# Query tiles of the first half turned by DMA instead of by matmuls, the pre-norm scale row first in the load queue, the second query weights issued two tiles sooner

## The chip, the cores and the metric

The kernel runs on eight cores of one Trainium2 chip, as one program. Each core takes 2048 of the 16384 rows of the sequence (and 128 rows ahead of them, for the window of the attention), and no core talks to another. The metric is the time of the slowest core in microseconds; less is better. On each core there are five engines with their own instruction queues: TensorE (PE: matmuls and transposes by a matmul with the identity), VectorE (DVE), ScalarE (ACT), GpSimd (POOL) and SyncE (SP, which issues DMAs). They meet in semaphores.

## The reference

One layer of a trunk that mixes attention and a convolution; `x` is 16384 x 2048, float32:

```
h = rms_norm(x, pre_norm_g)
p = h @ w_in + b_in
q, k, v, g_attn, glu_val, glu_gate, g_conv = split(p)
q, k = rope(q), rope(k)              # first 16 of 64 dims of each head
attn = window_attention(q, k, v, sinks) * silu(g_attn)   # 16 q heads, 2 kv heads, 128 keys
conv = conformer_conv(glu_val, glu_gate) * silu(g_conv)  # 31 taps, layer norm, pointwise
x = x + rms_norm(concat(attn, conv) @ w_out + b_out, post_norm_g)
```

`q` has 1024 columns, `k` and `v` 128 each, all others 1024.

## The kernel before

**Halves and stages.** A core works through two halves of 1024 rows (`superblock(s)`, s = 0 and 1), in tiles of 128 rows. In each half: the pre-norm and the transposes that put the channels of x on the partitions (`XT0`), the projections to k and v (`L785`), to the first 512 columns of q (`L650` in the first half, two halves of 256 columns a tile) and to the second 512 (`L667`, one tile at a time), the gate of the attention (`L905`), a long stage with the GLU, the convolution and the attention side by side, and last the pointwise matmul and the output projection (`L1282`), in whose time the second half's x is normed. Weights come by DMAs that POOL issues (they change float32 to bfloat16 on the way), in pieces of up to 2 MB into two slots of 16 KB a partition; x and constants come by DMAs that SP issues.

**The order by hand.** For the first half the work up to the second q projection is written out by hand in the string `SEQ_A`: a list of steps, each a letter group and a number n of a tile (n = 8 is the halo tile). The list fixes for every engine the order of its own instructions; the semaphores do the rest. The steps that matter here:

- `SQ.n`: ACT squares the x tile and takes the root. `N.n`: DVE norms it (`L539`), and SP is given the load of a later x tile (n + 5, so only for n up to 3). `B.n`: 16 transposes on TensorE (`L758`). `Ea.n`, `Eb.n`: their evictions, half on ACT (`L769`), half on DVE (`L771`).
- `KV.n`, `K1` to `K3`, `KT.n`, `KE.n`: projection to k and v (`L785`), bias and rope, transposes of k (`L816`) and their eviction by ACT.
- `QA.n`, `QB.n`: the two half projections of q (`L650`). `QF.n`: DVE adds the bias (`L837`). `QR.n`: POOL does the rope into a bfloat16 buffer `qb` (`L603` to `L614`); there are two such buffers. After `QR.5` POOL issues the load of the second q weights (`wload(w_in, 512)`, called wq1 below). `QT.n`: four transposes on TensorE (`L852`). `QE.n`: ACT copies them from PSUM to `MIX` (`L859`).

PSUM has eight banks, kept in a list `free`: a step takes the first of it and gives it back after the eviction. All engines work in order, so a step that waits holds what is behind it on its engine.

**After SEQ_A.** A loop over j = 1 to 8 projects a tile to the second 512 columns of q (`q_a`, `L667`; it takes the banks in turn), DVE adds the bias (`L670`) and does the rope into `qb`, and one tile later `q_b` makes four transposes (`L680`) and an eviction by ACT (`L683`) into `MIX`. Ahead of the loop POOL issues the load of the first gate weights (wga0), which go to the slot that `QB.7` has read last. `MIX` is first read by the scores of the attention (`L1036`), after the gate stage.

**The start.** SP issues x tile 0, row 0 of the pre-norm scale (8 KB, `grow`), positions, constants (`cpack`), and further x tiles. POOL's weight loads wait for x tile 0. Eight small matmuls (`L729`) copy the scale row to all partitions; DVE takes them from PSUM (`L734`), in its queue behind the rope tables, which need `cpack`.

The attention already uses a DMA that transposes: its probabilities (128 x 1024, bfloat16) are turned by a DMA that SP issues with `transpose=True` (`att_d`).

## Time and profile before

| | us |
|---|---|
| median of 3 runs (lowest, highest) | 1069.67 (1068.65, 1072.57) |
| the profiled execution | 1069.46 |
| its span on the slowest core, core 6 | 1067.9 |
| spans of the even cores 0, 2, 4, 6 | 1066.2, 1066.6, 1067.3, 1067.9 |
| spans of the odd cores 1, 3, 5, 7 | 1057.1, 1059.0, 1058.5, 1060.0 |
| TensorE busy | 1018.0 (95%) |
| VectorE, ScalarE, GpSimd busy | 544.9, 411.6, 212.7 |

A span runs from a core's first instruction to its last; the time of the execution has 1.56 us more around it. A line of a timeline begins with the start and the length in us, then engine, line of the code, operation, what is written and read, and how many instructions are merged; in brackets stands the idle time of the engine ahead of it and who ended it. The granted clock is a share of TensorE's full speed. Where nothing else is said, rows are of core 6.

### The profile page before, as it was taken

To read this page: it belongs to the slowest core of one execution; us is meant where nothing else is said; L and a number is where in the kernel's file an instruction comes from. 1 tells how busy PE (TensorE), PEld (TensorE's weight loads), DVE (VectorE), ACT (ScalarE), POOL (GpSimd) and SP (SyncE) were. 2 spreads that over 40 slices of the span, in tenths; PEclk is the share of its full clock that TensorE was granted. 3 is DMA by queue.
4 is the path that set the end of the run, shared out by engine and by line. 5 is a ranking of instruction groups with operands and counts; after the bars stand their busy time and mean duration, and the time that the engine had idled before them with its cause. 6 is when DMAs were issued, how large, how long until landed. Compare 5 with 4: busy or idle time off the path is not lost.

```text
span 1067.9 us, 17416 instructions; the slowest of 8 cores (1057.1 to 1067.9 us)
## 1 busy us (share of the span) xinstructions
PE 1018.0 (95%) x6746; PEld 540.1 (51%) x6746; DVE 544.9 (51%) x921; ACT 411.6 (39%) x1015; POOL 212.7 (20%) x216
## 2 busy tenths in 40 slices
PE   4888999899999999999999999989999999999996
PEld 2775444555555444444544644455555544444443
DVE  5464400467777375347636650045787738533334
ACT  4451221556565444044411212156566545302111
POOL 1180000124554500000000000022454450000000
PEclk9998999899999999999999999999999999999999
DMA  8928133759799789979499303356979976993434
GB/s 223 227 79 149 31 73 75 169 107 207 160 196 228 151 199 149 187 214 222 86 169 183 79 1 80 79 128 152 209 171 200 189 194 159 183 167 57 79 70 110
DMA packets 59698, 154.59 MB, mean 145 GB/s; under 512 B 36977, under 2 KB 37361, under 8 KB 49265
## 3 DMA queue, kind: packets, MB, share of 16 engines
q0 software_dynamic: 8928, 80.74, 41.9%
q1 hardware_dynamic: 50690, 72.75, 25.9%
q8 instruction: 54, 0.88, 0.3%
q14 instruction: 26, 0.21, 0.1%
HBM read 188.99 MB, written 36.83 MB: 211 GB/s over the span
## 4 chain that ended last, share of the span: by engine, by line
PE 63%; DVE 14%; ACT 9%; DMA 8%; issue 3%; POOL 2%; SPq 0%; ACTq 0%; DVEq 0%; POOLq 0%
PE psum L1282 16%; PE psum L1163 10%; PE psum L905 10%; ACT arena L1063 6%; PE psum L667 5%; DMA arena<-x_ext 4%; PE psum L950 4%; PE psum L960 3%; DVE arena L1050 3%; PE psum L1251 3%; DVE psum L1042 2%; DMA arena<-w_out 2%; PE psum L663 2%; DMA arena<-w_in 2%; DVE arena L1088 1%
## 5 line engine op out<-in xcount | busy, mean ns | idle before, releaser
L1282 PE MATMUL psum<-arena 128*128 128x512 bf16 x960 | 208.8, 379 | 0.0
L1282 PEld LDWEIGHTS psum<-arena 128*128 128x128 bf16 x960 | 93.6, 98 | 111.4
L950 PE MATMUL psum<-arena 128*128 128x352 bf16 (+1 forms) x768 | 124.9, 317 | 0.0
L960 PE MATMUL psum<-arena 128*128 128x352 bf16 (+1 forms) x768 | 121.1, 311 | 0.0
L1063 ACT ACTIVATE arena<-psum,arena 128x128 f32<-128x128 f32 x256 | 94.1, 368 | 55.9 <-DVE arena L1053 37.9
L1163 PE MATMUL psum<-arena 128*128 128x512 bf16 x512 | 111.5, 379 | 0.9 <-ACT arena L1011 0.9
L905 PE MATMUL psum<-arena 128*128 128x512 bf16 x512 | 111.2, 379 | 0.0
L950 PEld LDWEIGHTS psum<-arena 128*128 128x128 bf16 x768 | 73.8, 100 | 43.9 <-issue 7.0
L1042 DVE COPY_PREDICATED psum<-arena,psum 128x1024 f32<-128x1024 uint16 x32 | 38.7, 1210 | 110.1 <-PE psum L1036 110.1
L960 PEld LDWEIGHTS psum<-arena 128*128 128x128 bf16 x768 | 75.4, 98 | 38.1
L1300 ACT ACTIVATE arena<-arena 128x2048 bf16<-128x2048 f32 x15 | 28.6, 1909 | 152.2 <-DVE arena L1285 152.2
L1077 POOL TENSOR_TENSOR arena<-arena 128x1024 bf16<-128x1024 f32 x32 | 60.5, 1891 | 115.3 <-DVE arena L1076 115.3
L1163 PEld LDWEIGHTS psum<-arena 128*128 128x128 bf16 x512 | 49.7, 98 | 62.5 <-issue 3.4
L1285 DVE TENSOR_TENSOR arena<-psum,arena 128x512 f32<-128x512 f32 x60 | 41.4, 690 | 76.7 <-PE psum L1282 66.0
L905 PEld LDWEIGHTS psum<-arena 128*128 128x128 bf16 x512 | 49.9, 98 | 59.5
L968 DVE SCALAR_TENSOR_TENSOR arena<-arena 128x352 bf16<-128x352 f32 (+1 forms) x48 | 25.0, 520 | 99.5 <-ACT arena L963 99.5
L152 POOL DMA_DIRECT2D arena<-w_in x33 | 18.5, 569 | 245.5 <-PE psum L905 108.9
L667 PE MATMUL psum<-arena 128*128 128x512 bf16 x256 | 60.5, 391 | 3.8 <-DMA arena<-w_in 3.8
L1004 PE MATMUL psum<-arena 128*32 128x512 bf16 x1024 | 58.4, 379 | 0.0
L1251 PE MATMUL psum<-arena 128*128 128x512 bf16 x256 | 55.6, 379 | 0.0
L527 ACT ACTIVATE arena<-arena 128x2048 bf16<-128x2048 f32 x17 | 32.5, 1913 | 58.7 <-DMA arena<-x_ext 58.7
L152 POOL DMA_DIRECT2D out<-arena x15 | 13.1, 871 | 200.0 <-DVE arena L1285 110.6
(146 smaller groups left out, 1299.2 us busy)
## 6 DMA issues: line engine op xcount, KB each, us to landing
arena<-w_in POOLq DMA_DIRECT2D x12, 2048.0 KB, 13.4
arena<-x_ext SPq DMA_DIRECT2D x18, 1024.0 KB, 13.9
arena<-w_in POOLq DMA_DIRECT2D x15, 1024.0 KB, 9.6
out<-arena POOLq DMA_DIRECT2D x15, 1024.0 KB, 8.9
arena<-w_out POOLq DMA_DIRECT2D x6, 2048.0 KB, 19.8
scr<-arena SPq DMA_DIRECT2D x16, 264.0 KB, 3.1
arena<-scr SPq DMA_DIRECT2D x16, 264.0 KB, 4.6
arena<-scr SPq DMA_DIRECT2D x16, 263.8 KB, 5.6
```

The lines of the kernel that those rows point to most:

```text
L667: cx.op('pe', lambda e, k=k: e.matmul(out=bank[b], lhsT=xv[:, k, c0:c0 + 128], rhs=wq.ap[:, k, :], start=(k == 0), stop=(k == 15)), R=[wq, ...
L905: cx.op('pe', lambda e, k=k, b=b, c0=c0, c=c: e.matmul(out=bank[b], lhsT=wga[c // 4].ap[:, k, (c % 4) * 128:(c % 4 + 1) * 128], rhs=xv[:, ...
L950: cx.op('pe', lambda e, k=k: e.matmul(out=bank[bv][:, 0:n], lhsT=wbuf.ap[:, k, o:o + 128], rhs=xv[:, k, st:st + n], start=(k == 0), stop=( ...
L960: cx.op('pe', lambda e, k=k: e.matmul(out=bank[bg][:, 0:n], lhsT=wbuf.ap[:, k, o + 128:o + 256], rhs=xv[:, k, st:st + n], start=(k == 0), ...
L1004: cx.op('pe', lambda e, m=m, g=g, o=o: e.matmul(out=bank[by][32 * g:32 * (g + 1), :], lhsT=dg.ap[:, m, g, :], rhs=rs.ap[:, g, o:o + 512], ...
L1042: cx.op('dve', lambda e: e.copy_predicated(out=SV[:, :, 0, :], mask=msel_u.unsqueeze(1).broadcast_to([128, 8, 128]), data=SV[:, :, 1, :]), ...
L1063: cx.op('act', lambda e, h=h: e.activation(out=eu.ap[:, h, :], in_=SV[:, h, 0, :], func=AF.Exp, scale=0.125, bias=st["nm"].ap[:, h:h + 1], ...
L1077: cx.op('pool', lambda e: e.tensor_tensor(out=pu.ap, in0=eu.ap, in1=st["rden"].ap.unsqueeze(2).broadcast_to([128, 8, 128]), op=ALU.mult), ...
L1163: cx.op('pe', lambda e, k=k, b=b, c0=c0: e.matmul(out=bank[b], lhsT=wgc[c // 4].ap[:, k, (c % 4) * 128:(c % 4 + 1) * 128], rhs=xv[:, k, c0 ...
L1251: cx.op('pe', lambda e, k=k, b=b, t2=t2, c2=c2: e.matmul(out=bank[b], lhsT=wpw[c2 // 4].ap[:, k, (c2 % 4) * 128:(c2 % 4 + 1) * 128], rhs=z ...
L1282: cx.op('pe', lambda e, k=k: e.matmul(out=bank[b], lhsT=MIX.ap[:, k, j * 128:(j + 1) * 128], rhs=wo[n][k][0].ap[:, wo[n][k][1], :], start= ...
L1285: cx.op('dve', lambda e: e.tensor_tensor(out=y.ap[:, n * 512:(n + 1) * 512], in0=bank[b], in1=bout.ap[:, n * 512:(n + 1) * 512], op=ALU.ad ...
```

## The change

The transposes of q in the first half leave TensorE. `QT.n` now gives SP a DMA that transposes the tile from `qb` straight into `MIX`, `QE.n` is gone, and in `SEQ_A` each `QT.n` stands right behind its `QR.n`; the order of all other steps is as it was. The loop on the second q weights does the same for s = 0 (the second half keeps its matmuls). `qb` has four buffers in the first half instead of two. The scale row is the first load on SP, ahead of x tile 0. The load of wq1 is issued after `QR.3` instead of after `QR.5`.

```diff
+        s_qt = [cx.dsem("qt%d" % i) for i in range(4)]
...
-            qb = [at([512], BF16) for _ in range(2)]
+            NQ = 4 if s == 0 else 2
+            qb = [at([512], BF16) for _ in range(NQ)]
...
+            def q_d(g, j, b_):
+                cx.dma('sp', MIX.ap[:, 4 * g:4 * g + 4, (j - 1) * 128:j * 128], b_.ap, s_qt[j % 4], R=[b_],
+                       W=[mix_t[4 * g + t][j - 1] for t in range(4)], transpose=True)
...
+                cx.dma('sp', grow.ap[0:1, :], gpre_d[0:1, :], s_gpre, W=[grow], nowait=True)
                 p1_load(0, 1, 0, bufs)
-                cx.dma('sp', grow.ap[0:1, :], gpre_d[0:1, :], s_gpre, W=[grow], nowait=True)
...
                 def f_QR(n):
...
-                    if n == 5:
+                    if n == 3:
                         wq.append(wload(w_in, 512))
 
                 def f_QT(n):
-                    b_ = qb[n % 2]
-                    b = own_b['QT', n] = free.pop(0)
-                    for t in range(4):
-                        cx.op('pe', lambda e, t=t: e.transpose(
...
-                def f_QE(n):
...
+                    q_d(0, order[n], qb[n % NQ])
...
                 b_ = q_a(1, j, wq1)
...
-                later(lambda j=j, b_=b_: q_b(1, j, b_))
+                if s == 0:
+                    q_d(1, j, b_)
+                else:
+                    later(lambda j=j, b_=b_: q_b(1, j, b_))
```

## Rows read from the trace of the kernel before

**Rows 1.** The page's first part, then core 7's span and clock.
```profile
PE 1018.0 (95%) x6746; PEld 540.1 (51%) x6746; DVE 544.9 (51%) x921; ACT 411.6 (39%) x1015; POOL 212.7 (20%) x216
...
core 7: 1060.0 us, clock 0.991
```

**Rows 2.** The chain that ended last: start, length, what.
```profile
4.83 24.69 DMA arena<-x_ext
...
76.85 18.01 DMA arena<-w_in
...
443.59 16.75 DMA arena<-x_ext
```

**Rows 3.** TensorE's groups by line: busy, mean ns, idle before, releaser.
```profile
L552 PE MATMUL psum<-arena 128*128 128x128 bf16 x128 | 8.4, 219 | 0.9 <-DVE arena L539 0.8
...
L852 PE MATMUL psum<-arena 128*128 128x128 bf16 x32 | 3.1, 218 | 4.5 <-POOL arena L614 4.5
```

**Rows 4.** Timeline of core 6, 56 to 102 us.
```profile
56.14 2.62 DVE L539 SCALAR_TENSOR_TENSOR arena<-arena 128x2048 bf16<-128x2048 f32 x1
...
58.91 1.05 PE L758 MATMUL psum<-arena 128*128 128x128 bf16 x16
...
64.79 0.50 POOL L614 CAST arena<-arena 128x384 bf16<-128x384 f32 x1
...
65.44 0.38 PE L852 MATMUL psum<-arena 128*128 128x128 bf16 x4 [2.26 <-POOL arena L614]
65.66 2.96 PE L650 MATMUL psum<-arena 128*128 128x256 bf16 x16
...
80.14 1.91 PE L650 MATMUL psum<-arena 128*128 128x256 bf16 x16
81.88 3.66 PE L785 MATMUL psum<-arena 128*128 128x256 bf16 x32
...
95.00 6.30 PE L667 MATMUL psum<-arena 128*128 128x512 bf16 x16 [3.77 <-DMA arena<-w_in]
...
101.36 3.62 PE L667 MATMUL psum<-arena 128*128 128x512 bf16 x16
```

**Rows 5.** Timeline of core 7, 78 to 96 us.
```profile
78.41 3.66 PE L785 MATMUL psum<-arena 128*128 128x256 bf16 x32
...
88.47 3.61 PE L667 MATMUL psum<-arena 128*128 128x512 bf16 x16 [0.72 <-DVE arena L792]
...
92.15 3.62 PE L667 MATMUL psum<-arena 128*128 128x512 bf16 x16
```

**Rows 6.** Stretches: busy us of the engines, granted clock, DMA share, GB/s.
```profile
60.00:77.00 17.00, 13.16 (x124) 11.28 (x124) 11.44 (x12) 10.46 (x15) 12.92 (x18) 0.90 0.00 1
...
95.00:105.00 10.00, 10.00 (x40) 4.14 (x41) 2.23 (x8) 0.82 (x3) 0.00 (x0) 0.73 0.85 159
...
100.00:120.00 20.00, 20.00 (x112) 9.80 (x111) 10.40 (x33) 3.44 (x8) 0.00 (x0) 0.99 0.20 42
```

**Rows 7.** DMA issues of core 7 at 73.4 us: size, us to landing.
```profile
arena<-w_in POOLq DMA_DIRECT2D x1, 2048.0 KB, 13.3
```

**Rows 8.** A transpose alone (landing, stretch, packets), and one beside a weight load.
```profile
arena<-arena SPq DMA_TRANSPOSE x1, 3.0
...
222.00:224.90 2.90, 2.90 (x48) 1.33 (x50) 0.80 (x3) 2.60 (x11) 0.00 (x0) 1.00 0.47 90
...
DMA packets 1090, 0.33 MB, mean 30 GB/s; under 512 B 1056, under 2 KB 1056, under 8 KB 1090
...
arena<-arena SPq DMA_TRANSPOSE x1, 10.5
```

**Rows 9.** Timeline of the first 20 us.
```profile
1.52 0.32 SPq L152 DMA_DIRECT2D arena<-gpre_bc  x1
...
10.26 0.23 DVE L726 CAST arena<-arena 128x128 bf16<-128x128 f32 x1 [8.94 <-DMA arena<-cpack]
...
14.29 2.48 DVE L734 COPY arena<-psum 128x512 f32<-128x512 f32 x4
```

More of the change, by code:

```diff
@@ L255 @@
 SEQ_A = """
-SQ.0 SQ.1 N.0 N.1 B.0 SQ.2 Eb.0 B.1 Ea.0 SIN.0 N.2 Ea.1 Eb.1 B.2 Ea.2 Eb.2 SQ.3 KV.0 N.3 KV.1 KV.2
-K1.0 K1.1 K2.0 B.3 Ea.3 K1.2 QA.0 K2.1 Eb.3 K2.2 QA.1 K3.0 K3.1 K3.2 KT.0 KT.1 KE.0 KT.2 QA.2 KE.1
-KE.2 QA.3 KV.3 QB.0 K1.3 SQ.4 QB.1 QF.0 K2.3 QR.0 N.4 QB.2 QF.1 SQ.5 B.4 QT.0 QE.0 QR.1 QF.2 K3.3
-QB.3 Eb.4 Ea.4 N.5 QR.2 KT.3 QA.4 QT.1 QE.1 KE.3 SQ.6 QF.3 B.5 QT.2 QR.3 QB.4 Eb.5 Ea.5 N.6 QE.2
-QT.3 SQ.7 QA.5 QF.4 B.6 QR.4 QE.3 N.7 QB.5 Ea.6 SQ.8 QT.4 Eb.6 B.7 QF.5 QA.6 Ea.7 QR.5 Eb.7 N.8 QE.4
-QB.6 QT.5 QF.6 QE.5 B.8 QR.6 QA.7 Ea.8 Eb.8 QT.6 QE.6 QB.7 KV.4 QF.7 QR.7 KV.5 K1.4 K2.4 K3.4 QT.7
-KV.6 QE.7 K1.5 K2.5 KT.4 K3.5 KE.4 KV.7 K1.6 K2.6 KT.5 K1.7 KE.5 KV.8 K3.6 K2.7 K3.7 K1.8
+SQ.0 SQ.1 N.0 N.1 B.0 SQ.2 Eb.0 B.1 Ea.0 SIN.0 N.2 Ea.1 Eb.1 B.2 Ea.2 Eb.2 SQ.3 KV.0 N.3 KV.1 KV.2 K1.0 K1.1
+K2.0 B.3 Ea.3 K1.2 QA.0 K2.1 Eb.3 K2.2 QA.1 K3.0 K3.1 K3.2 KT.0 KT.1 KE.0 KT.2 QA.2 KE.1 KE.2 QA.3 KV.3 QB.0
+K1.3 SQ.4 QB.1 QF.0 K2.3 QR.0 QT.0 N.4 QB.2 QF.1 SQ.5 B.4 QR.1 QT.1 QF.2 K3.3 QB.3 Eb.4 Ea.4 N.5 QR.2 QT.2
+KT.3 QA.4 KE.3 SQ.6 QF.3 B.5 QR.3 QT.3 QB.4 Eb.5 Ea.5 N.6 SQ.7 QA.5 QF.4 B.6 QR.4 QT.4 N.7 QB.5 Ea.6 SQ.8 Eb.6
+B.7 QF.5 QA.6 Ea.7 QR.5 QT.5 Eb.7 N.8 QB.6 QF.6 B.8 QR.6 QT.6 QA.7 Ea.8 Eb.8 QB.7 KV.4 QF.7 QR.7 QT.7 KV.5
+K1.4 K2.4 K3.4 KV.6 K1.5 K2.5 KT.4 K3.5 KE.4 KV.7 K1.6 K2.6 KT.5 K1.7 KE.5 KV.8 K3.6 K2.7 K3.7 K1.8
 """
@@ L656, in q_a @@
                 cnt["q"] += 1
-                f, b_, r1, r2 = qf[n % 2], qb[n % 2], rt1[n % 2], rt2[n % 2]
+                f, b_, r1, r2 = qf[n % 2], qb[n % NQ], rt1[n % 2], rt2[n % 2]
                 c0 = xcol(s, j)
@@ L841, in f_QR @@
                 def f_QR(n):
-                    f, b_ = qf[n % 2], qb[n % 2]
+                    f, b_ = qf[n % 2], qb[n % NQ]
                     rope(f.ap.rearrange("p (h d) -> p h d", d=64), b_.ap.rearrange("p (h d) -> p h d", d=64),
                          8, order[n], rt1[n % 2], rt2[n % 2], [f], [b_], 'pool', 'pool')
-                    if n == 5:
+                    if n == 3:
                         wq.append(wload(w_in, 512))
                 def f_QT(n):
-                    b_ = qb[n % 2]
-                    b = own_b['QT', n] = free.pop(0)
-                    for t in range(4):
-                        cx.op('pe', lambda e, t=t: e.transpose(
-                            out=bank_bf[b][:, t * 128:(t + 1) * 128], in_=b_.ap[:, t * 128:(t + 1) * 128],
-                            identity=ident_bf), R=[b_, idn], W=[BK[b]])
-                def f_QE(n):
-                    j = order[n]
-                    b = own_b['QT', n]
-                    cx.op('act', lambda e: e.copy(
-                        out=MIX.ap[:, 0:4, (j - 1) * 128:j * 128],
-                        in_=bank_bf[b][:, 0:512].rearrange("p (t n) -> p t n", n=128)),
-                        R=[BK[b]], W=[mix_t[t][j - 1] for t in range(4)])
-                    free.append(b)
+                    q_d(0, order[n], qb[n % NQ])
                 wq = []
@@ L867, in superblock @@
                          "K2": f_K2, "K3": f_K3, "KT": f_KT, "KE": f_KE, "QA": f_QA, "QB": f_QB, "QF": f_QF, "QR": f_QR,
-                         "QT": f_QT, "QE": f_QE}
+                         "QT": f_QT}
                 def play(text):
```

## The prediction
> **What bounds the kernel now.** I read the page first: TensorE is busy 1018.0 of 1067.9 us [rows 1], so time can come only from TensorE's own work, from its idle stretches or from its clock. Then the table of cores: core 7 ends at 1060.0, core 6 at 1067.9; the other even cores lie within 2 us of core 6, the other odd ones end 1.0 to 2.9 us ahead of core 7. The reader should ask where an even core loses 8 us to its neighbour. The chain of waits answers: on core 6 it passes from the POOL ropes into the load of w_in that starts at 76.85, and from there into the second q projection at 95.00 [rows 2]. TensorE's groups by line show 4.5 us idle in front of the q transposes of the first stage (L852), which wait for POOL's L614 [rows 3]. The timelines of cores 6 and 7 then give the prices. Core 6 stands 3.77 us for that load until 95.00, and its first group (L667) of 16 matmuls takes 6.36 us to the next group's start (101.36); core 7 starts at 88.47, after 0.72 us for a bank, and takes 3.68 [rows 4, 5]. In 95 to 105 the granted clock of core 6 averages 0.73, a mix of 1.2 and 2.4 GHz, after an idle 3.77 us [rows 4, 6]. From the second group on, cores 6 and 7 need 966.5 and 967.9 us to their ends. So the 8 us are this one wait, and what is won before the second group is won at the end, since all later loads are released by TensorE, DVE or POOL.
>
> **The change, part by part.** The sum is made on core 6 against its own execution, 1069.46 us (span 1067.9 and 1.56 around it). That is 0.2 under the median 1069.67; I don't scale.
>
> *(a) Up to the first late K/V projection (L785), 81.88.* Out go QT.n/QE.n: 8 times four transposes and an ACT eviction. The transposes cost TensorE 0.22 us each set, start to start (65.44 to 65.66) and made it stand for POOL, 2.26 us at the longest, 4.5 in all [rows 3, 4]; after the 2.26 the next group ran 2.96 instead of 1.91 and the B transposes 1.70 instead of 1.06 [rows 4]. What is late next? DVE. B.5 still starts at 58.91, since DVE's norm N.5 ends at 58.76 whatever TensorE does [rows 4]; the 0.62 us won ahead of it turns into waiting there. After it DVE has, without a gap: Eb.5 from 60.00 to 60.69, then N.6, QF.4, N.7, Eb.6, QF.5, Eb.7, N.8. With 2.5 for a norm (0.15 and 2.35), 0.69 for an Eb and 0.68 for a QF this is 10.2, so 70.9. ACT has three squares of 2.3 and three evictions of 1.0 in it, under 10, and no longer sits behind QE.1 at 58.91 when SQ.6 (59.66) is due. TensorE has five half projections of 1.74 (80.14 to 81.88) and two B sets of 0.89, 10.5 from 59.80. Then B.8, QA.7, QB.7: 0.14 + 0.89 + 3.48, so L785 could start at 75.4. A norm beside POOL takes 2.62 instead of 2.35 [rows 4], three of them add 0.8: 76.2. I take 75.9: **6.0 us**.
>
> *(b) From there to L667.* Before: 81.88 to 95.00, 13.1. After, wq1 is issued when POOL ends QR.3, 64.79 + 0.50 = 65.3, against 76.85 [rows 4]. POOL's ropes to that point keep their times; the issue (0.58) comes ahead of QR.4. POOL's next load, wga0, is wanted eight tiles of 3.45 us after L667 begins, at 112.6; QR.7 ends near 80, and 32 us are more than the 18.0 of the slowest wq1 [rows 2]. The load takes 13.3 us on core 7 and 18.0 on core 6 [rows 2, 7]; DMA is free, as x is in by 60 (share 0.00 in 60 to 77) [rows 6]. Landing 78.6 to 83.3. TensorE's own work is core 7's 78.41 to 88.47 without the 0.72, 9.34 [rows 5], less one QT set: 9.1, so it asks at 85.0. No wait: **4.0 us**. The bank of the first group is then one that K1.7 gave back, a projection earlier, so core 7's 0.72 goes as well.
>
> *(c) The clock.* No 3.77 idle, so the first group takes 3.68 instead of 6.36: **2.7 us**.
>
> *(d) The loop on the second q weights.* 8 sets of transposes (L680) at 0.22, as above [rows 4]: **1.8 us**. DVE is busy 10.40 of the 20 us from 100 to 120 [rows 6], so TensorE sets the pace. The 8 ACT evictions are hidden today and give nothing.
>
> *(e) What the DMA transposes cost.* Of this shape there is no row; the nearest is the attention's, 128x1024, double the size. Alone it lands in 3.0 us and keeps the DMA engines busy 0.47 of 2.9 us, 1.4 us; so about 0.7 here, 16 times 11 us, of which five tiles (3.4 us) meet wq1. Beside a 1 MB weight load it lands in up to 10.5 us [rows 8]. SP's issue is 1.25 us; behind it on SP stands nothing until the attention's own first transpose, 198 us in, as N.n hands SP its last x load at n = 3. Readers: the scores, after the gate stage. Four qb buffers give a transpose four tiles to drain, and then POOL or DVE waits. Bounds for the path: 0, or the 3.4 us that push wq1 beyond 85.0 (first rival). I take 0.
>
> *(f) Scale row first.* x tile 0 moves back by one issue, 1.06 to 1.52, and the weight loads wait for that tile. The row's matmuls can start sooner, but DVE copies them at 14.29, after the rope tables that wait for cpack until 10.26; and later the fourth x tile, issued at 4.83 and 24.69 us in landing, holds all [rows 2, 9]. So no gain, and a loss of 0 to 0.46: I take **-0.3**.
>
> Sum: 6.0 + 4.0 + 2.7 + 1.8 - 0.3 = 14.2, so **1055.3 us**. A check from the other side: core 7 has no wait and no slow first group. From its B.5 at 57.08 the same 17.0 us give 74.1 for 78.41, 4.3; with 0.2 (a QT set), 0.7 (the bank), 1.8 and -0.3 it gains 6.7 and ends at 1053.3, as a time 1054.9. The odd cores thus end just under core 6; a larger gain on the even ones wouldn't show.
>
> **Rivals.** *First: wq1 is still late.* It takes core 6's 18.0 and all of the five transposes: 65.3 + 18.0 + 3.4 = 86.7; 1.7 us wait, and 2.7 for the clock come back: 1059.7. For it: 18.0 on even cores, whose neighbour loads at the same time. Against it: half of that load ran beside wga0, issued 8 us behind; this one won't. 0.14.
>
> *Second: the cores of a pair come into step.* Today an even core trails by 8 to 9 us; after, by about 2. If their loads then share, the reload of x for the second half, 16.75 us on the chain, becomes as long as at the start, 24.69 [rows 2]; the B transposes of the second half (L552), which stand behind it, already wait 0.9 us [rows 3], so up to 8 us return, 4 in the middle: 1059.3. Against it: they wait in no other tile. 0.11.
>
> *Third, slower: the transposes don't drain.* If each cost 9.8 us, one after the other, as beside 1 MB loads: tile 4 (of 0 to 15) lands at 54.5 + 5 x 9.8 = 103.5, DVE's first rope of the L667 loop waits for its buffer until then, and the last for tile 11, until 172; the last of the eight banks is free at 174, while the gate projection asks for it at 85.0 + 15 x 3.45 = 136.8: 37 us lost, 1092. It decides from 6.7 us a tile (54.5 + 12 x 6.7 + 2 = 137: a stall at all), and at 7.9 all the gain is gone. Against it: those 9 to 10.5 us were the weight load's; alone the double size takes 3.0, and from 60 to 65 and after each load there is room to catch up. 0.05.
>
> The Trainium skill ("DMA: Bandwidth & Descriptors", "Queues, rings and completion order") says that each engine takes packets from the queues in turn. With 1056 small packets for a double transpose [rows 8], against few large ones of a weight load, a transpose would then land when the load beside it ends, which the rows of 3.0 and 10.5 us agree with; tiles would be late per load, not 9.8 each, and wq1 hardly delayed. By it the sum stays 1055.3, and the first and third rivals would have less than the chances that the rows give them above.
>
> **How the numbers follow.** Forecast 0.70 (own range 1053 to 1057.5, from 75.4 to 76.2 in (a), 0 to 0.46 in (f), and 1 us for what the second half makes of it), first rival 0.14, second 0.11, third 0.05. Range 1052.5 to 1061.5. Half a per cent, about what a measurement here can tell from no change, is 5.3 us: faster means under 1064.3. Forecast and two rivals lie there; a mixture of both rivals could reach the band: faster 0.92, same 0.03, slower 0.05.
>
> **What would show it.** Right: L667 starts near 85 on even cores with no DMA wait, its first group takes 3.7 us, groups follow at 3.45; L785 near 76; no POOL or DVE wait on a transpose worth 2 us; odd and even cores within 2 us. Wrong: a DMA wait in front of L667 (first), a longer wait of L552 near 463 (second), DVE L603 or POOL L603 waiting for a DMA and TensorE standing in L905 (third), or L785 later than 78, which breaks (a).

## The result, and the profile after

The changed kernel takes 1060.44, 1061.37 and 1061.44 us; the ratio to the kernel before, run beside it, is 0.992, with an interval of 0.9899 to 0.9941. Four others of its seven runs fell into a state in which one die's clock is low (1083.86 to 1241.02 us); they pull the median to 1083.86 and are left out here and below. So the change is faster, by some 8.5 us (6.3 to 10.8), where 14.2 were forecast. The profiled run is the one of 1060.44 us.

TensorE's busy time, from the page, and the spans of two pairs of cores:

```profile
PE 1007.3 (95%) x6625; PEld 534.6 (50%) x6682; DVE 545.9 (52%) x921; ACT 402.8 (38%) x999; POOL 215.1 (20%) x216
```
```profile
core 2: 1058.9 us, clock 0.990
core 3: 1049.8 us, clock 0.992
...
core 6: 1057.1 us, clock 0.990
core 7: 1051.7 us, clock 0.993
```

TensorE of the slowest core works 10.7 us less than before [rows 1]. Core 7 went from 1060.0 to 1051.7 us, core 6 from 1067.9 to 1057.1. The forecast said that cores 6 and 7 would end within 2 us of each other; they are still 5.4 apart, cores 2 and 3 even 9.1.

The first stage came out as predicted. The timeline of core 6, to be held against [rows 4] (L763 is the old L758, L790 the old L785, L668 the old L667):

```profile
59.34 1.05 PE L763 MATMUL psum<-arena 128*128 128x128 bf16 x16 [1.34 <-DVE arena L539]
...
75.96 5.40 PE L790 MATMUL psum<-arena 128*128 128x256 bf16 x48
...
85.00 3.61 PE L668 MATMUL psum<-arena 128*128 128x512 bf16 x16
88.45 0.39 PE L821 MATMUL psum<-arena 128*128 128x128 bf16 x4
89.61 3.61 PE L668 MATMUL psum<-arena 128*128 128x512 bf16 x16 [0.77 <-ACT arena L828]
93.06 0.28 PE L821 MATMUL psum<-arena 128*128 128x128 bf16 x2
93.17 9.01 PE L668 MATMUL psum<-arena 128*128 128x512 bf16 x41
```

L790 starts at 75.96, the first L668 group at 85.00, with no wait in front of it, and takes 3.61 us. One thing is new: the second group stands 0.77 us for ACT, which empties the bank of a K transpose. POOL's issue of wq1 on core 6, the landings of 60 to 84 us, and what POOL waits for:

```profile
67.59 0.58 POOL L152 DMA_DIRECT2D arena<-w_in  x1
```
```profile
arena<-w_in POOLq DMA_DIRECT2D x1, 2048.0 KB, 17.3
arena<-arena SPq DMA_TRANSPOSE x5, 11.5
```
```profile
POOL arena L606 <- DMA arena<-arena: 7.6, 1, 7.6
```

The q transposes do queue up beside the weight load (11.5 us in the median), and POOL stands 7.6 us for one of them; TensorE doesn't wait for that POOL work. The weights came just in time: issued at 67.59, 2.3 us later than the forecast had it, they landed at 84.9, 0.1 us ahead of the first L668 group.

By the first scores (the old L1036, now L1030) core 6 is 13.6 us ahead of before (169.2 against 182.8), core 7 by 4.7 (168.9 against 173.6). The table follows all cores through four landmarks, each the start of the first or last instruction of a TensorE line on a core. "Stage" runs from the first scores to the last L944 (the old L950, matmuls on the glu weights) of the first half; "pointwise" from there to the first L1245 (the old L1251, the pointwise convolution); "reload" from that to the first L552, the transposes of the second half's x. The last column is from all runs that are counted (22 of the kernel before, beside e1 and e2 below; 3 of the changed one).

| kernel | pairs apart at first scores | stage | pointwise | reload | pair's span, first / second core (median) |
|---|---|---|---|---|---|
| before | 7.1 to 9.2 | 159.3 to 162.0 | 71.6 | 51.8 | 1058.4 / 1065.5 |
| after | 0.3 to 2.8 | 160.2 to 160.6 and 163.5 to 166.8 | 70.6 to 71.7 | 51.8 | 1050.0 / 1057.6 |

In the stage the even cores, which caught up but still come 0.3 to 2.8 us behind their neighbours, now need 163.5 to 166.8 us, the odd ones 160.2 to 160.6. TensorE's waits for the masked probabilities show a part of it, on core 2 and then on core 3, 165 to 340 us (total, times, longest):

```profile
PE psum L1094 <- DVE arena L1082: 6.2, 7, 2.8
```
```profile
PE psum L1094 <- DVE arena L1082: 2.7, 7, 1.2
```

The other part is the clock. Busy time of PE, PEld, DVE, ACT and POOL, granted clock, DMA share and GB/s in the stage, core 2 and then core 3:

```profile
168.00:335.00 167.00, 157.01 (x1370) 90.90 (x1370) 110.58 (x169) 93.34 (x327) 65.13 (x51) 0.97 0.82 166
```
```profile
168.00:328.00 160.00, 154.20 (x1368) 90.54 (x1369) 109.82 (x170) 93.13 (x327) 64.18 (x51) 0.99 0.83 173
```

Core 2 waits 3.5 us longer for the probabilities and works 2.8 us longer at a clock of 0.97 for 0.99, together about the 6.5 us between the two stages.

L1082 works on what the DMA has transposed. Landings in the stage, core 2 and then core 3, and last core 2 of the kernel before:

```profile
arena<-w_in POOLq DMA_DIRECT2D x6, 1024.0 KB, 11.3
...
arena<-arena SPq DMA_TRANSPOSE x14, 9.5
out<-x_ext SPq DMA_DIRECT2D x7, 13.7
```
```profile
arena<-w_in POOLq DMA_DIRECT2D x6, 1024.0 KB, 9.1
...
arena<-arena SPq DMA_TRANSPOSE x15, 6.6
out<-x_ext SPq DMA_DIRECT2D x7, 11.9
```
```profile
arena<-w_in POOLq DMA_DIRECT2D x6, 1024.0 KB, 9.2
...
arena<-arena SPq DMA_TRANSPOSE x14, 7.0
```

In both kernels every core issues six of its sixteen transposes 0.1 us behind a half load (a 1 MB half of a piece of weights), and each of these lands 0.3 to 2.5 us after that load. What is new is the length of the load: 8.4 to 9.2 us in the median on all cores before, 8.7 to 9.2 on the odd cores after, 10.5 to 11.7 on the even ones. One of the late transposes, in the chain of waits of core 2, with the POOL issue that starts beside it and SP's copy behind it:

```profile
237.90 13.69 DMA arena<-arena
...
251.61 1.41 DVE arena L1082
...
253.04 1.65 DVE arena L1082
...
254.83 0.62 PE psum L1094 x3
...
256.41 4.24 PE psum L944 x16
```
```profile
237.78 0.58 POOL L152 DMA_DIRECT2D arena<-w_in  x1
```
```profile
237.90 1.27 SPq L152 DMA_TRANSPOSE arena<-arena  x1
239.21 2.04 SPq L152 DMA_DIRECT2D out<-x_ext  x1
```

A weight half load, the transpose and a copy of x into out start within 1.5 us of each other, and the transpose lands 13.7 us later. TensorE waits 3.9 us in two pieces, and the L944 group behind takes 4.31 us in the timeline instead of 2.56. The granted clock is 0.61 in the stretch behind the waits, between the levels of 1.2 and 2.4 GHz, and 1.00 in 236 to 241 us:

```profile
256.00:261.00 5.00, 5.00 (x24) 2.59 (x21) 4.90 (x7) 0.00 (x0) 4.42 (x3) 0.61 0.93 205
```

Behind the reload the cores go on to differ: the second half's stage, between the same landmarks, takes 158.7 us on core 2 (156.3 before) and 154.1 to 156.7 on the others.

### The profile page after: what moved, and what is told of

It is laid out like the page before. It is cut to its first block, busy times and chain, and to the rows that moved or that the text cites. A ratio compares the mean times of both kernels' runs of the same rounds, so it can differ in the third digit from the quotient of the medians.

```text
span 1058.9 us, 17240 instructions; the slowest of 8 cores (1049.1 to 1058.9 us)
## 1 busy us (share of the span) xinstructions
PE 1007.3 (95%) x6625; PEld 534.6 (50%) x6682; DVE 545.9 (52%) x921; ACT 402.8 (38%) x999; POOL 215.1 (20%) x216
## 4 chain that ended last, share of the span: by engine, by line
PE 68%; DVE 13%; ACT 7%; DMA 6%; issue 3%; POOL 2%; SPq 0%; ACTq 0%; DVEq 0%
PE psum L1276 19%; PE psum L899 10%; PE psum L1157 10%; PE psum L1245 5%; PE psum L668 5%; ACT arena L1057 5%; DMA arena<-arena 4%; PE psum L944 3%; PE psum L954 3%; DMA arena<-x_ext 2%; DVE arena L1044 2%; DVE psum L1036 2%; PE psum L664 2%; PE psum L651 2%; DVE arena L1082 2%
## 5 line engine op out<-in xcount | busy, mean ns | idle before, releaser
L1276 PE MATMUL psum<-arena 128*128 128x512 bf16 x939 | 207.2, 379 | 1.1
L944 PE MATMUL psum<-arena 128*128 128x352 bf16 (+1 forms) x768 | 125.6, 318 | 0.0
L1157 PE MATMUL psum<-arena 128*128 128x512 bf16 x498 | 110.1, 379 | 1.2 <-issue 0.5
L899 PE MATMUL psum<-arena 128*128 128x512 bf16 x502 | 110.5, 379 | 0.5
L944 PEld LDWEIGHTS psum<-arena 128*128 128x128 bf16 x768 | 74.2, 100 | 44.6 <-issue 7.1
L1036 DVE COPY_PREDICATED psum<-arena,psum 128x1024 f32<-128x1024 uint16 x32 | 38.7, 1210 | 109.6 <-PE psum L1030 109.6
L1294 ACT ACTIVATE arena<-arena 128x2048 bf16<-128x2048 f32 x15 | 28.6, 1909 | 152.2 <-DVE arena L1279 152.2
L668 PE MATMUL psum<-arena 128*128 128x512 bf16 x249 | 56.2, 379 | 1.4 <-ACT arena L828 0.8
L1245 PE MATMUL psum<-arena 128*128 128x512 bf16 x252 | 55.4, 379 | 0.2
L947 ACT ACTIVATE arena<-psum,arena 128x352 f32<-128x352 f32 (+1 forms) x48 | 26.1, 545 | 76.5 <-PE psum L944 74.3
```

The costliest lines, as they stand in the source:

```text
L668: cx.op('pe', lambda e, k=k: e.matmul(out=bank[b], lhsT=xv[:, k, c0:c0 + 128], rhs=wq.ap[:, k, :], start=(k == 0), stop=(k == 15)), R=[wq, ...
L899: cx.op('pe', lambda e, k=k, b=b, c0=c0, c=c: e.matmul(out=bank[b], lhsT=wga[c // 4].ap[:, k, (c % 4) * 128:(c % 4 + 1) * 128], rhs=xv[:, ...
L944: cx.op('pe', lambda e, k=k: e.matmul(out=bank[bv][:, 0:n], lhsT=wbuf.ap[:, k, o:o + 128], rhs=xv[:, k, st:st + n], start=(k == 0), stop=( ...
L1036: cx.op('dve', lambda e: e.copy_predicated(out=SV[:, :, 0, :], mask=msel_u.unsqueeze(1).broadcast_to([128, 8, 128]), data=SV[:, :, 1, :]), ...
L1157: cx.op('pe', lambda e, k=k, b=b, c0=c0: e.matmul(out=bank[b], lhsT=wgc[c // 4].ap[:, k, (c % 4) * 128:(c % 4 + 1) * 128], rhs=xv[:, k, c0 ...
L1245: cx.op('pe', lambda e, k=k, b=b, t2=t2, c2=c2: e.matmul(out=bank[b], lhsT=wpw[c2 // 4].ap[:, k, (c2 % 4) * 128:(c2 % 4 + 1) * 128], rhs=z ...
```

## Experiments

All ratios are against the kernel before on the same chip. "First" and "second" are the cores of a pair by their order at the end; either core of a pair can be the second one. The chips differ: the kernel before takes 1067.7 to 1071.9 us on them in the median, so kernels of different chips are better compared by their ratios.

### What the parts bring: late weights in the new kernel, early weights in the old

e1, on the changed kernel, and e2, on the kernel before:

```diff
-                    if n == 3:
+                    if n == 5:
                         wq.append(wload(w_in, 512))
```
```diff
-                    if n == 5:
+                    if n == 3:
                         wq.append(wload(w_in, 512))
```

> The changed kernel with the second q weights issued behind QR.5 again; all else as changed. Theory (step): the changed kernel loses about 5 us of its gain on the even cores in the attention stage of the first half (from the first scores, L1030, to the last convolution taps, L944: 164 to 167 us there, 161.7 to 162.0 before), because the two cores of a pair now enter it 1 to 3 us apart instead of 8 to 9, and their transfers meet. The late weights make the even cores wait again in front of the first L668 group (about 7 us with the slow first group, about 3 on odd cores), so the pair enters the stage some 5 us apart and the stage is shorter again on even cores, about 162 to 163: the end moves by less than 3 us, about 1060 to 1063. Rival (the new transposes): the loss comes from the 16 DMA transposes and what they leave on the queue; the stage stays at 164 to 167 on even cores, the wait comes on top: 1066 to 1068.

> The kernel before with one edit: the second q weights issued behind QR.3 instead of QR.5; the q transposes stay matmuls. Theory (step): the even cores no longer wait 3.8 us in front of the first L667 group and gain 5 to 6.5 us to the first scores, the odd ones at most 1; the pair enters the attention stage 2 to 3 us apart, and the even cores lose 3 to 4 us in it (164 to 166 us instead of 162) though there is no new transpose: 1066 to 1067. Rival (the new transposes): the stage keeps its 162 us and the whole gain is there at the end: about 1063.5.

e1: 0.999 (0.9979 to 1.0); e2: 0.9988 (0.9979 to 0.9997). Neither part alone brings more than some 2 us of the 8.5. The time of e1 (1067.9 in the median) is that of the rival, but not for its reason, since two of the four pairs got the shorter stage back (below). The theory had the late weights too cheap: the first L668 groups start at 86.3 to 92.6, 2 to 8 us later than in the changed kernel, on all cores. e2 is near the theory's 1066 to 1067 (1067.5): its even cores are 4.7 to 7.5 us sooner at the first scores than before, and at the end the second cores of pairs stand at 1064.2 in the median, 1.3 less than before. It wasn't all lost where the theory put it: only core 7, 0.5 us behind core 6, lost in the stage (165.0), and core 4, 3.7 us behind core 5, lost 4.0 us in the second half's stage instead (160.1; 156.1 before).

The pairs inside these runs say more than the times. In six kernels that issue the stage's transfers alike (before, after, e1, e2, and e8 and e17 below) the 13 pairs that were 0.2 to 2.9 us apart at the first scores each had one core at 163.5 to 166.8 us in the stage; the 11 pairs that were 3.7 to 9.2 apart had none above 162.9. In all 13 it was the core that came later to the first scores, be it by 0.2 us; its half loads took 10.5 to 11.9 us in the median, those of its neighbour 8.6 to 9.5. In e1 the pairs 2/3 and 6/7 (0.6 and 0.2 us apart) lost time, the pairs 0/1 and 4/5 (5.0 and 6.8) didn't.

### Copies of x into out

e3 moves the eight copies of the first half in front of the stage, one behind each gate chunk, in the changed kernel; e4 does it in the kernel before; e5 leaves them out; e7 issues them from POOL.

```diff
+                if s == 0:
+                    cx.dma('sp', out_d[r0:r0 + 128, :], x_ext[...], s_cp, R=[gateA[c]], ...)
```
```diff
-                    cx.dma('sp', out_d[r0:r0 + 128, :], x_ext[...], s_cp, ...)
+                    cx.dma('pool', out_d[r0:r0 + 128, :], x_ext[...], s_cp, ...)
```

> The changed kernel with the eight copies of x into out of the first half taken out of the attention stage and issued one behind each gate chunk (L905 loop before it), where the DMA share was 0.43 to 0.52. Theory (step, with the copies as half of the colliding bytes): the probability transposes of even cores land in about 7 us instead of 8.3 to 9.4, the stage takes 162 us or less on even cores: 1055.5 to 1057. Rival (the weight half loads alone delay the transposes): no change, 1059 to 1061. Rival (the gate stage has no room): wga1 or the first glu weights come late, TensorE waits ahead of 168: 1062 or more.

> The same move of the copies in the kernel before. Theory (step): the cores of a pair are 8 us apart there and the even ones lose next to nothing to each other; the stage stays at 161 to 162 us: 1068 to 1070. Rival (the copies cost this stage as much in any phase): as much is gained as in the changed kernel, 1065 or less.

> The changed kernel without the eight copies of x into out in the first half, whose rows are then written and not added to (the residual of the first half is left out). So far either core of a pair can be the trailing one; pairs that enter the attention stage less than 1.2 us apart had one core at 163.5 to 166.8 us there, pairs over 3.7 us apart none above 162.9, in the kernels before, changed, e1 and e2 alike. Theory (step), if the copies are what the two cores take from each other: no core takes more than 162 us in the stage, also in pairs that enter it together, and both ends come at about 1050 (the leading core's end of the changed kernel): about 1052 to 1055. Rival (the weight half loads alone): trailing cores stay at 163.5 to 167, 1058 to 1061.

> The changed kernel with the copies of x into out issued by POOL, behind the weight half loads on POOL's queue, instead of by SP behind the transposes; both halves. Nothing is left out. If a transpose is late because a copy stands ahead of it on SP's queue: transposes land in 6 to 7 us on all cores, no core above 162 in the stage, 1053 to 1056. If what counts is bytes in flight on the pair's memory, whatever the queue: 163 to 167 on trailing cores as in the changed kernel, 1058 to 1061. If the half loads now come too late behind copies: waits for w_in in front of the glu matmuls, over 1062.

e3: 1.0121 (1.0093 to 1.0149), e4: 1.0139 (1.012 to 1.0158). The gate stage had no room, as the last rival of e3 said; e4 missed both its ranges. The glu weights came late in both (on core 2 of e4 the wait is 10.2 us). Landings of core 2 of e3 from 110 to 170 us, and TensorE's wait:

```profile
arena<-w_in POOLq DMA_DIRECT2D x3, 2048.0 KB, 35.4
out<-x_ext SPq DMA_DIRECT2D x8, 19.5
```
```profile
PE psum L948 <- DMA arena<-w_in: 15.0, 1, 15.0
```

The DMA share of 0.43 to 0.52 that I had read as room was not room. e7: 1.0634 (1.0613 to 1.0655); with the copies on POOL's queue the transposes are later, not sooner (12.5 us in the median on core 3, 23.0 us of L1094's waits). They stand behind no copy on SP's queue there, so that place alone isn't what makes them late; what POOL's queue adds is left open.

e5 is the telling one: its stage is 160.3 to 162.5 us on seven cores, and 165.1 on one of a pair that entered it 1.0 us apart (the earlier one, for once). So the copies are part of it, not all. And no time is gained: 1059.72 and 1066.46 us, because four cores lose time right behind the stage (73.0, 74.7, 84.4 and 85.5 us to the pointwise convolution instead of 70.6). Core 0's chain, and POOL's issue of the 2 MB load of the last gate weights:

```profile
344.35 28.09 DMA arena<-arena
```
```profile
344.55 0.58 POOL L152 DMA_DIRECT2D arena<-w_in  x1 [0.27 <-issue]
```

The last transpose starts 0.2 us ahead of a 2 MB load that lands in 27.5 us, and it lands with it.

### Weight loads beside the transposes

e6 leaves the six half loads of the first half's stage out; e13 leaves them out in both halves and makes the 2 MB load wait for the last transpose.

```diff
             wh = mk(O_WB + i * 16384 + h * 8192, [8, 512], BF16)
-            cx.dma('pool', wh.ap, ...)
+            if not skip:
+                cx.dma('pool', wh.ap, ...)
```
```diff
-            wgc[1] = wload(w_in, 4864, R=[rs])
+            wload2(w_in, 4864, 0, R=[rs, landed[15]])
+            wgc[1] = wload2(w_in, 4864, 1, R=[rs])
```

> The changed kernel without the six half loads of w_in that are issued inside the attention stage of the first half (its last chunks compute with the weights of the first ones). Theory (step), if the half loads are what the cores take from each other: no core above 162 us in the stage, about 1052 to 1055. If the copies alone are it: 163.5 to 167 on trailing cores, 1058 to 1061. If either suffices to bring the loss, neither this nor the run without copies shows less than 163.5.

> The changed kernel without the six half loads of w_in in the attention stage of either half (the last chunks compute with stale weights), and with the 2 MB load that follows as two halves, the first of which waits until the last transpose has landed. Without the half loads (e6) every core took 160.1 to 160.5 us in the stage, but the pairs then parted at the last transposes (waits of 10 to 12 us, a transpose of 28.1 us beside the 2 MB load). Theory (late transposes beside weight loads are all that parts the cores of a pair, and the changed kernel's missing 5 us): no core over 162 in the stage, none over 72 from the last L944 convolution to L1245, both cores of a pair within 3 us of each other, all at 1049 to 1052 at the end: 1051 to 1054. Rival (cores of a pair part by about 7 us wherever they meet, whatever is done here): trailing cores still end 6 to 8 us behind, 1057 to 1061.

e6: 0.9981 (0.994 to 1.0022). All eight cores take 160.1 to 160.5 us in the stage, in pairs that were 0.8 to 2.3 us apart: without half loads nobody loses there. In the profiled run, one of the longer ones (1075.69 us, the shortest 1059.32), the loss comes at the last transposes instead, up to 92.0 us to the pointwise convolution; on core 2:

```profile
PE psum L1095 <- DVE arena L1083: 10.8, 2, 10.6
```

e13: 0.988 (0.9866 to 0.9894), 1058.37 to 1059.5 us. Stage 160.1 to 160.4, pointwise 70.6 to 70.7, on every core. Yet neither expectation fits the end: pairs end 4.5 us apart in the median, not 3 and not 6 to 8, and the time is lost at a third place, the reload of x: 54.1 to 54.9 us on the even cores. L553, the transposes of x, waits there on core 2:

```profile
PE psum L553 <- DVE arena L540: 3.3, 2, 2.9
```

### The loop's transposes

e8 gives the eight transposes of the second q weights back to TensorE and ACT.

```diff
-                if s == 0:
-                    q_d(1, j, b_)
-                else:
-                    later(lambda j=j, b_=b_: q_b(1, j, b_))
+                later(lambda j=j, b_=b_: q_b(1, j, b_))
```

> The changed kernel with the eight transposes of the loop on the second q weights done by matmuls and ACT again; those of the first stage stay with the DMA. Term (d) of the prediction says that both cores of a pair reach the first scores 1.8 us later (about 171 instead of 169). Theory (step): both cores lose it alike, so it is lost at the end too: 1062. Rival (the DMA transposes that are still on their way delay what follows): the stage gets shorter by what the loop loses, 1060 or less.

0.9949 (0.993 to 0.9967), 1062.98 us in the median. From the first L668 group to the gate stage it takes 30.2 to 30.5 us, the changed kernel 28.6 to 28.9: the loop on the DMA is worth about 1.6 us there (forecast 1.8). Both cores of a pair keep it to the end, as the theory said: first and second cores end 2.1 and 2.4 us later than in the changed kernel. The rest of that is at the pointwise convolution, 71.3 to 72.2 us in e8, 71.6 in the kernel before and 70.6 to 70.7 on seven cores of the changed one; no run shows why.

### Loads held back until the transposes have landed

In e9 each half load waits for the transpose issued before it, in e10 the copies as well, e11 is e10 on the kernel before; in e12 the second half load of a pair comes two ticks sooner, so that it isn't late.

```diff
-                       W=[pc], transpose=True)
+                       W=[pc, landed[ui]], transpose=True)
...
-                    w_ = wload2(w_in, (3328, 3840, 4352)[(c - 2) // 2], c % 2)
+                    w_ = wload2(w_in, (3328, 3840, 4352)[(c - 2) // 2], c % 2, R=[landed[2 * c - 1]])
```

> The changed kernel, in which each weight half load of the attention stage, and the 2 MB load behind it, waits until the last transpose of probabilities that SP issued before it has landed; both halves, nothing left out. In the run without copies the last transpose was issued at 344.35, 0.2 us ahead of that 2 MB load, and landed 28.1 us later, with the load (27.5): 12.2 us of TensorE. Theory (a transpose that starts beside a weight load lands with it, and that is what a core loses when its pair is in step): waits of L1094 on L1082 shrink to about 3 us on all cores, no core above 162 us in the stage, trailing cores come nearer to the leading ones, 1052 to 1057. Rival (the pair keeps some 7 us between its cores whatever is done about the transposes): the stage is shorter, and the trailing core loses it later: 1058 to 1061. Rival (POOL, waiting for a landing, holds up the softmax products behind it): waits of L1094 grow on all cores, over 1062.

> As the run before, and each copy of x into out waits for the odd unit's transpose too. Theory: the odd transposes now start alone on their core and land in 3 to 5 us; the even ones meet load and copy. If the copies count as much as the loads: 1 to 3 us below the run before. If not: within 1 us of it. Rival (the copy moves onto the even transposes): they land later than 10 us, and the gain is lost, 1060 or more.

> The same waits for loads and copies in the kernel before. Theory (step): its pairs enter the stage 7 to 9 us apart and lose next to nothing to each other there, so there is little to win: 1066 to 1069, at most 2 us. Rival (the transposes cost TensorE as much in any phase): as much is gained as in the changed kernel.

> As the run with the loads behind the transposes (e9: waits of L1094 down to 0.9 us, all eight cores within 6 us at the end, but 5.5 us of waiting for w_in in front of L944 in the first half and 4.2 in the second, 2.1 to 2.3 in front of the gate projection of the convolution each time). Changed against it: the second half load of a pair is issued two ticks (about 10 us) sooner, behind the even unit's transpose, and the 2 MB load is issued as two halves, of which only the first is waited for by the first eight matmuls. Theory (late transposes are what makes the trailing core, and the late weights all that e9 lost): no waits for w_in, the stage at 160 to 162 on all cores, both cores of a pair near 1050: 1051 to 1056, below the changed kernel. Rival (two half loads in one chunk meet the transposes and the neighbour's transfers, and the lateness moves into the weights or the even transposes): 1060 to 1070.

All are slower: 1.0066 (1.0043 to 1.0088), 1.0247 (1.022 to 1.0273), 1.0349 (1.0303 to 1.0395), 1.0193 (1.017 to 1.0216). The waits of core 4 in e9, first half:

```profile
PE psum L944 <- DMA arena<-w_in: 5.5, 2, 3.5
...
PE psum L1159 <- DMA arena<-w_in: 2.1, 1, 2.1
PE psum L1095 <- DVE arena L1083: 0.9, 4, 0.3
```

The transposes are no longer late, and in the profiled run the pairs end 0.4 to 2.2 us apart. But now the weights are late on every core. In e12 they aren't, and the transposes are late again, 11.5 us of waits on core 4. The stage's DMA share is 0.82 to 0.83 in the changed kernel (cores 2 and 3): what is held back there comes late somewhere else.

### The instant of the half loads

e14 moves each half load 8 us ahead in its chunk, behind the store of the chunk before, and changes no bytes; e15 adds the 2 MB load behind the last transpose, as in e13.

```diff
-                if c >= 2:
-                    w_ = wload2(w_in, (3328, 3840, 4352)[(c - 2) // 2], c % 2)
...
                 conv_store(c)
+                if 1 <= c <= 6:
+                    w_ = wload2(w_in, (3328, 3840, 4352)[(c - 1) // 2], (c - 1) % 2)
```

> The changed kernel with each half load issued some 8 us sooner in the chunk: behind the store of chunk c (c = 1 to 6), 6 us after the even unit's transpose and 8 us ahead of the odd one's, instead of in the same microsecond as the odd unit's transpose. Nothing left out. Theory (a transpose lands with the load that it starts beside): the odd transposes no longer start beside a fresh load, waits of L1094 shrink on trailing cores, the stage takes 161 to 163 there: 1055 to 1059. Rival (the phase doesn't matter, the bytes of the pair do): the same 163 to 167 as the changed kernel, 1059 to 1062. Rival (the even transposes are hit instead): over 1062.

> The run before with the 2 MB load behind the last transpose, as two halves. Theory: takes away the last place where the pairs part; 2 to 4 us below the run before. Rival: no difference within 1 us, since the pairs have parted by then.

e14: 160.2 to 160.7 us in the stage on all eight cores, though its pairs were 2.7 to 4.7 us apart, so that only some of them would have lost time before. The time got worse, 1.0064 (1.0034 to 1.0094), since the last transposes are hit as in e5. Core 6 waits 10.9 us for one of them, and its chain has

```profile
343.31 26.71 DMA arena<-arena
```

The 2 MB load that began 0.3 us behind it took 35.2 us, 8.8 us past the transpose's landing.

e15 takes the hit on the last transposes away: stage 160.2 to 161.6, pointwise 70.5 to 70.6, with pairs only 0.4 to 2.1 us apart at the first scores. Landings in the stage, 168 to 330 us, and L1095's waits on core 5, the later one of its pair:

```profile
arena<-w_in POOLq DMA_DIRECT2D x6, 1024.0 KB, 12.5
...
arena<-arena SPq DMA_TRANSPOSE x14, 6.4
```
```profile
PE psum L1095 <- DVE arena L1083: 2.3, 5, 1.2
```

The half loads are slower than on core 2 of the changed kernel (12.5 for 11.3), its DMA engines busier (0.87 for 0.82), and yet a transpose takes 6.4 us for 9.5: no transpose starts beside a half load any more, and it is the instant, not the bytes, that made them late. Its time is 0.9897 (0.9883 to 0.9911), 1060.39 us in the median: at best some 2.5 us under the changed kernel's 0.992, with intervals that overlap. The loss has moved to the reload again, 52.8 to 56.0 us instead of 51.8. Core 0, waits from 395 to 530 us and the x tile in its chain:

```profile
PE psum L552 <- DVE arena L539: 3.7, 2, 3.3
```
```profile
433.07 18.12 DMA arena<-x_ext
```

### Slack at the reload

e16 (on e15) and e17 (on the changed kernel) put the first two transposes of x two output groups later; e18 (on e15) loads the pre-norm scale, 1 MB that stood ahead of the x tiles on SP's queue, some 70 us sooner.

```diff
-            PB = [6, 8, 11, 13, 16, 18, 20, 22]
+            PB = [8, 10, 12, 14, 16, 18, 20, 22]
```
```diff
             cx.dma('sp', gpost.ap, gpost_d, s_gpost, W=[gpost])
+            if more:
+                bufs = p1_bufs(1)
+                cx.dma('sp', bufs[2].ap, gpre_d, s_gpre, W=[bufs[2]])
...
-                cx.dma('sp', bufs[2].ap, gpre_d, s_gpre, R=[w2], W=[bufs[2]])
...
-                p1_load(1, 1, 0, bufs)
+                p1_load(1, 1, 0, bufs, R=[w2])
```

> The kernel of e15 (half loads 8 us sooner in the chunk, the 2 MB load behind the last transpose), in which the first transposes of the second half's x (L552) stand two output groups later, behind groups 8 and 10 instead of 6 and 8. In e15 every core took 160.3 to 161.6 us in the attention stage and 70.6 to the pointwise convolution, pairs stayed 1 to 6 us apart, and the loss came at the reload of x instead: 3.7 us of waiting in front of L552, 53 to 56 us from L1247 to L552 where the kernels before and changed take 51.8. Theory (a pair in step pays at the first joint load that TensorE has no slack for; give each of them slack and nothing is paid): the wait is gone, L1247 to the last L552 shrinks by 3 to 5 us on the later cores, 1055 to 1057.5. Rival (it is paid at the next joint load, whatever is done): 1059 to 1061.

> The same move of the first two L552 sets in the changed kernel alone. Theory (its pairs have parted in the attention stage, so x comes in time there: 51.8 us): nothing to win, 1059.5 to 1061.5. Rival (the later place is better for any pair): 1 to 3 us below the changed kernel.

> The kernel of e15 with one edit: the 1 MB load of the pre-norm scale for the second half, which stood ahead of the first x tile on SP's queue (issued at 432.6 on core 0 of e15, the x tile behind it landed 18 us later), goes right behind the loads of the output bias and the post-norm scale, some 70 us sooner; the x loads stay where they are. Moving the first two L552 sets later (e16) only put them behind evictions that wait for the accumulating stores, so that run did not test the slack. Theory (a pair in step pays at the one place where TensorE has no slack for a late load): the first x tile lands 3 to 4 us sooner, the wait of L552 goes from 3.7 to under 1 us, L1247 to L552 falls from 53 to 56 back to 51.8 to 52.5, and the end to 1056 to 1058. Rival (it is paid at the next joint load): 1059.5 to 1061.

e16: 0.9931 (0.9915 to 0.9947); e17: 0.9972 (0.9953 to 0.9991), worse than the changed kernel. As a pair they are the cleanest test of the instant: same chip, and the only difference is what e15 does. The four pairs of e17 enter the stage 0.6 to 2.1 us apart, and each has a core at 164.6 to 165.1; those of e16 enter it 0.2 to 1.2 us apart, and none has a core above 160.5. The difference of some 4 us in time is clear of both intervals. For the reload the edit was bad: the second set stands 6.46 us, because the norm that it needs is now behind an eviction on DVE that waits for an accumulating store. Core 1 of e16, DVE and then TensorE:

```profile
471.11 0.69 DVE L1282 TENSOR_TENSOR arena<-psum,arena 128x512 f32<-128x512 f32 x1 [3.12 <-DMA out<-arena]
...
472.50 2.35 DVE L539 SCALAR_TENSOR_TENSOR arena<-arena 128x2048 bf16<-128x2048 f32 x1
```
```profile
475.00 1.87 PE L552 MATMUL psum<-arena 128*128 128x128 bf16 x16 [6.46 <-DVE arena L539]
```

e18: 0.988 (0.9859 to 0.9902); 1056.81, 1056.84, 1056.88 and 1056.95 us. Nothing is left out of it, and it is some 4 us under the changed kernel (0.988 for 0.992; the intervals overlap only from 0.9899 to 0.9902). The slowest core of its profiled run, core 2, from 395 to 530 us, and its x tile:

```profile
PE psum L552 <- DVE arena L539: 2.1, 1, 2.1
```
```profile
432.00 14.48 DMA arena<-x_ext
```

The x tile lands in 14.48 us instead of the 18.12 on core 0 of e15. Five cores reload in 51.8 us, the others in 52.1, 53.1 and 56.1; on the last of these (core 6) the output weights are 2.5 us late instead. Pairs end 5.0 us apart in the median. So the theory's number came out, and the rival keeps a part: a pair in step still pays something where it next loads together.

## Why the prediction was right in its steps and wrong in its end

*Which step failed.* The sentence "what is won before the second group is won at the end, since all later loads are released by TensorE, DVE or POOL". The release does shift with TensorE. But the landing doesn't depend on the release alone: it depends on what the other core of the pair has under way, and a load that lands later takes the transpose issued beside it along. The even cores won 11.5 to 13.6 us up to the first scores and kept 7.7 to 10.8 at the end. On core 6, for which the sum was made, 13.6 of the 14.2 were there at the first scores; the stage took 1.6 back, and the end came 10.8 sooner. The slowest core is now core 2: it won 13.0, lost 5.0 in the first half's stage and 2.4 in the second's, and was left with 7.7. The loss in the first stage goes with pairs in step (13 of 13 against 0 of 11); for what is lost in the second half no such count holds, since core 4 of e2, which lost 4.0 us there, came to it 4.6 us behind its neighbour.

*(a) to (c)* held: 75.96 for 75.9, 85.00 for 85.0, no wait, 3.61 for 3.68. There is luck in how closely. B.5 started 0.4 us later than in (a) (59.34 for 58.91), and the way from it to L790 was 0.4 shorter (16.6 for 17.0; of the three norms in it one took 2.61 us and two 2.35, where the upper bound had 2.62 for all). In (b) the issue of wq1 was 2.3 us late, and the landing at 84.9 lies beyond the forecast's 78.6 to 83.3; 0.1 us more, and the first rival's wait would have begun. Without (b) the even cores still win 2.6 to 9.5 us up to the first scores (e1), with (b) and (c) alone 4.7 to 7.5 (e2); at the end of either next to nothing is left.

*(d)* was 1.6 us by e8, not 1.8. What the loop gives back is a new wait of 0.77 us at its second group, so that on core 7 the way from L668 to the gate shrank by only 0.6 us, from 29.5 to 28.9. The forecast had the bank's wait vanish; it moved one group on and from DVE to ACT. The 1.0 us that the pointwise convolution gave on most cores stood in no term.

*(e)* held for the path, though the transposes of q landed in 11.5 us beside the weights and POOL stood 7.6 us.

*(f)* can't be read: the first K/V projection starts at 23.5 to 26.6 us before and at 23.9 to 26.8 after, and at 23.6 to 27.1 in e8, which has the same head as the changed kernel.

*The check on core 7* said 6.7 us and 1053.3; it ended at 1051.7, a gain of 8.3. The first cores of pairs came down from 1058.4 to 1050.0 in the median, 8.4 us; there the forecast was low. Its terms didn't bring that: core 7 had won 4.7 at the first scores, and 3.6 came behind them, 1.0 of it at the pointwise convolution and 2.3 behind the reload.

*The second rival* named the mechanism, cores of a pair in step, with 4 us and 0.11. It looked for it at the reload of x, where the chain of waits showed the longest load [rows 2], and the changed kernel loses nothing there (51.8 us). The first place where a pair in step pays is the attention stage, and a loss there sets the cores apart again before the reload. A loss at the reload of 2.3 to 3.1 us (even cores of e13) and 1.0 to 4.1 us (e15) appeared when the stage no longer set the pair apart. What should have been weighed is the row of a transpose that lands in 10.5 us beside a weight load [rows 8]: the prediction asked what such landings do to the new transposes and not to the sixteen old ones of each half, which TensorE does wait for.

*The first rival* didn't come (no DMA wait before L668); *the third* came as a shadow, POOL's 7.6 us, off the path.

The Trainium skill ("DMA: Bandwidth & Descriptors", "Queues, rings and completion order") has each engine take packets from its queues in turn, from which the prediction drew that a transpose lands when the load beside it ends. The traces agree for the half loads: in the six kernels named above all 288 transposes of the first half's stage that were issued 0.1 us behind one landed 0.2 to 2.5 us after it. Beside the 2 MB load it depends on the start: 28.1 us beside a load of 27.5 that began 0.2 us later (e5), but 26.7 beside one of 35.2 that began 0.3 us later (core 6 of e14), and 3.1 where the load began 1.4 us later (core 0 of the changed kernel).

What stays open: why it is the later core of a pair whose loads become longer, and what it is that the two share; a count of a shared resource stands in no row. The runs show that the later one can be either core, and that it is the instant of the weight loads against the transposes that decides in the stage. No run set the cores of a pair apart on purpose: that their distance matters rests on 24 pairs as they fell.

## What to carry to other kernels

When a change takes a wait away from some cores only, ask what their neighbours will have under way when they arrive together; here the trailing cores kept only a part of what they had won, once they came into step with the leading ones. Issue a transposing DMA that somebody waits for some microseconds ahead of or behind a large load, not in the same instant: 8 us were enough here. When a loss moves on each time it is removed (transposes, last transposes, reload), look for the next joint load before you call a cure a failure: e14 alone was slower, e15 at best a little faster, and only e18 gained 4 us.

## What the runs showed of the hardware that I had not expected

- Cores 2i and 2i + 1 end some 7 us apart in the kernels that issue the stage's transfers alike (medians of 7.0 before, 7.6 after, 7.1 in e1, 6.4 in e2, 7.9 in e8), whatever their distance at the first scores, and which of the two is first changes from run to run. In e9 it is 1.0, in e15 4.6.
- A transpose of 128x1024 that lands alone in 3.0 us [rows 8] took 26.7 us (e14) and 28.1 us (e5) where a 2 MB load began 0.2 to 0.3 us behind it.
- A DMA share of 0.43 to 0.52 left no room for eight copies of 1 MB: three weight loads of 2 MB beside them took 35.4 us in the median (core 2, 110 to 170 us), 16.1 without the copies.
- The same copies from POOL's queue instead of SP's made the kernel 6.3% slower.
